# Sums over partitions as two fp32r passes, and matmul groups of the own tile moved one gate column later

## The chip, the cores and the metric

The kernel runs on the eight NeuronCores of one Trainium2 chip. The cores run the same program, each on its own window of the sequence, and exchange nothing. The metric is the device time of one execution in microseconds (us), which ends with the slowest core.

Each core has TensorE (PE, matmuls; its weight loads are listed as PEld), VectorE (DVE), ScalarE (ACT), GpSimd (POOL) and SyncE (SP, which here issues every DMA). Matmuls write PSUM banks.

## What is computed

One layer of an encoder trunk over x (1, 2048, 1024) in fp32. The parts that matter here:

```python
h = _rmsnorm(x, mix_norm)                       # needs sum over 1024 features of x*x, per token
z = h @ w_in                                    # split into u, v, q, f, i, og, gates
a = gelu(u) * mix(layernorm(gelu(v)))           # gMLP branch, blocks of 128 positions
# HGRN2 branch, per head (4 heads, 128 x 128 state), chunkwise:
#   o = A(q, k, decay) @ v + (q * exp(G)) @ state
#   state = exp(G_last) * state + (k * exp(G_last - G)).T @ v
b = _rmsnorm(o, norm_g) * silu(og)              # sum over the 128 rows of a head of o*o
y = sigmoid(gate_a) * (a @ w_br_gm) + sigmoid(gate_b) * (b @ w_br_hg)
x = x + y @ w_out
x = x + conv_ffn(_rmsnorm(x, ffn_norm))         # again a sum of squares per token
return _rmsnorm(x, final_norm)
```

## The kernel before

Features lie on partitions, tokens on the free axis. A core owns 256 tokens (W = 258 with a halo of two) and recomputes what the recurrence needs of the tokens before them: eight tiles of 256 tokens, of which the last (OWN = 7) is its own and tile 6 (PRE) the one before. Every large product is made in fp32r: each operand is split into a high part (fp32r, made by ACT with a Copy) and a low part (the remainder, made by DVE with a subtract), and `three` issues hi x hi and hi x lo for eight k-blocks (L1208, L1209) and then lo x hi for eight (L1215). That is 24 matmuls for a column of 128 outputs, called a unit below. A sum over partitions, by contrast, is a single plain fp32 matmul with an all-ones stationary operand; the trace shows each plain fp32 matmul as two MATMUL records.

Five instruction streams are written out by hand, one for each engine, and meet in semaphores; the order in the code is the order on the engine. The places that the change touches:

- **Tiles 1 to 7** (`for n in range(1, TILES)` in each stream). PE makes four forget columns (`forget_column(n, 0..3)`), the state update of the tile before (`update`, 16 records, L1353), two blocks of token-major values (`values`, 24 matmuls of 512 columns each, L1317 to L1319) and the flips (`flip_keys`: four transposes of 128 x 128 for two heads, L1332). In between stands `spread_sums(n + 1)` (L1246), the ones matmul over the sum of squares of the next tile. It starts a chain: ACT `root` (Sqrt) -> DVE `normalise` (Reciprocal and eight multiplies) -> ACT `upper_h` -> DVE `lower_h` (L779), whose h_lo the first column of tile n + 1 needs. `lower_h` marks two halves; k-blocks 0 to 3 need the first, 4 to 7 the second. Tiles 0 and 1 are scaled another way, so the first such chain is that of tile 2.
- **The own tile.** PE: `level(0..2)`, then the 16 gate columns `gate(n)` (one unit each, of the streamed weights U_GATE + n) with other work between them: `level(3..5)`, `level(6)`, the own state update (L1456), the mix of the gMLP branch (L1464 to L1466), the output o of the recurrence (L1477 to L1482) and the sum over o squared (L1490, three ones matmuls of 344 columns). DVE merges a level's scores by `merge(i)` (two COPY_PREDICATED, L1004); `level(i)` for i of 3 and more reuses a PSUM bank and waits for `merge(i - 3)`. ACT evaluates each gate and then splits the next weight unit: `behind(m)` makes w_hi of unit m + 4 (ACT, L421), and the `behind(m)` of DVE makes its w_lo (L725). Raw weights have three buffers, split weights four; SP loads a unit when the raw buffer is free.
- **Start of the ConvFFN.** DVE adds each output column into the residual and keeps a running sum of squares (`add_square`, L1087); PE makes up column 0 with weights and un-normalised rows, then the ones matmul over that sum (L1560), ACT takes the root (L643), DVE the reciprocal, and normalised rows are first needed by up column 5 (EARLY).

Of the kernel before, what the change touches and what calls it, by code (L numbers as in the profile page):

```python
# [10 lines left out]
P = 128  # L11
# [3 lines left out]
NH = 4  # L15
# [122 lines left out]
def build(nc, x_t, w_units, par, masks_in, ident_in, gm_wt, ln_b, gm_bs, out):  # L138
# [102 lines left out]
    o_sq = place("o_sq", [P, NH * W], F32, at_qk)  # L241
    y_hi = place("y_hi", [P, KD, W], F32R, arena)
# [47 lines left out]
    last_diag, last_spread, last_added = sem("last_diag"), sem("last_spread"), sem("last_added")  # L290
    h2_made, h2hi_made, h2lo_made = sem("h2_made"), sem("h2hi_made"), sem("h2lo_made")
# [118 lines left out]
    def _(act):  # L410
# [28 lines left out]

        def root(n):  # L440
# [94 lines left out]
        for n in range(1, TILES):  # L535
# [58 lines left out]
        for n in range(0, 4):  # L594
            gate(n)
# [10 lines left out]
        gate(5)  # L606
# [4 lines left out]
        for n in range(6, 11):  # L611
# [3 lines left out]
        for n in range(11, 2 * KD):  # L615
            gate(n)
# [19 lines left out]
        for c in range(KD):  # L636
# [3 lines left out]
            act.activation(hu_hi[:, c, :], res[:, c, :], ACT.Copy, scale=par_col(C_FFNN + c)).then_inc(hu_hi_made, 1)  # L640
        behind(U_OUT + KD - 1)
# [65 lines left out]
    def _(dve):  # L707
# [24 lines left out]
        def sum_squares(n):  # L732
# [6 lines left out]
            dve.tensor_tensor(h_f32[:, 0, :], h_f32[:, 0, :], h_f32[:, 1, :], ALU.add).then_inc(sum_made, 1)  # L739

# [137 lines left out]
        for n in range(1, TILES):  # L878
# [146 lines left out]
        behind(U_GATE + 2)  # L1025
# [12 lines left out]
        behind(U_GATE + 3)  # L1038
# [3 lines left out]
        behind(U_GATE + 5)  # L1042
# [47 lines left out]
        for c in range(KD):  # L1090
# [7 lines left out]
            add_square(outsq_made, outsum_made, c, slice(0, W))  # L1098
        behind(U_OUT + KD - 1)
# [102 lines left out]
    def _(pe):  # L1202
# [14 lines left out]

        def bank_free(n):
# [15 lines left out]
        def spread_sums(n):  # L1234
            pe.wait_ge(sum_made, n + 1)
            if n:
                pe.wait_ge(rms_made, n)
            if n < RAW_TILES:

                for b in range(BLK):  # L1240
# [5 lines left out]
            pe.matmul(bank[7][:, 0:T], ones[:, :], h_f32[:, 0, :], start=True, stop=True).then_inc(spread_done, 1)  # L1246
# [123 lines left out]
        for n in range(1, TILES):  # L1370
# [87 lines left out]
        gate(2)  # L1458
# [10 lines left out]
        gate(3)  # L1469
# [211 lines left out]
```

## Time and profile before

| what | value |
|---|---|
| median of 3 runs | 579.92 us (579.84, 579.92, 580.95) |
| profiled execution, device time | 581.75 us |
| its longest core span | 580.0 us (core 4) |
| spans of cores 0 to 7 | 576.8, 577.9, 577.0, 576.9, 580.0, 576.1, 577.3, 579.4 us |
| mean granted TensorE clock, cores 0 to 7 | 0.996, 0.995, 0.995, 0.997, 0.992, 0.997, 0.996, 0.992 |
| PE busy, core 4 | 97% of the span, 4240 MATMUL records |
| DVE, ACT, POOL busy, core 4 | 74%, 53%, 0% |
| DMA queue's share of 16 engines | 41.3% |

The profiled execution took 1.75 us more than its longest span; that lies around the instructions. Matmuls overlap in the array, so the time that one costs PE is read from the starts of successive records, not from a record's own length.

### The profile page before, as it was taken

The page shows a single profiled execution, that of the slowest core. Times are in us where ns is not written, and L with a number is a line of the kernel's source. Part 1 is how long each engine was busy: PE and PEld are TensorE (multiplying, and loading weights), DVE is VectorE, ACT ScalarE, POOL GpSimd, SP SyncE. Part 2 cuts the span into 40 slices and gives each one's busy share as a digit, 9 for nine tenths or more (in the row PEclk, how much of TensorE's full clock was granted, in tenths as well). Part 3 has the DMA queues.
Part 4 walks back from the last instruction along what each step waited for, and adds up shares of the span by engine and source line. Part 5 has one row for each costly group of instructions (what it writes and reads, how often), then busy time and mean ns, then how long its engine had stood idle before and what let it go on. Part 6 is the DMA issues. An engine that isn't in the chain of part 4 may idle for free.

```text
span 580.0 us, 10427 instructions; the slowest of 8 cores (576.1 to 580.0 us)
## 1 busy us (share of the span) xinstructions
PE 562.5 (97%) x4240; PEld 538.1 (93%) x4240; DVE 429.1 (74%) x768; ACT 307.4 (53%) x475; POOL 1.7 (0%) x8
## 2 busy tenths in 40 slices
PE   3999999999999999999899999999999999999995
PEld 2989889898989989989899999999999999999995
DVE  3699895876959465945756868789999888885552
ACT  4684554464635114436237554557776666666541
POOL 0000000000000000000000000000000000000000
PEclk9999999999999999999899999999999999999998
DMA  7953022030300002464232565565576555547641
GB/s 207 298 173 115 22 88 100 10 110 1 110 0 2 1 1 77 142 181 146 74 110 98 186 189 181 154 207 149 170 214 202 182 185 182 183 156 242 218 144 73
DMA packets 27712, 76.61 MB, mean 132 GB/s; under 512 B 2320, under 2 KB 10768, under 8 KB 27664
## 3 DMA queue, kind: packets, MB, share of 16 engines
q1 hardware_dynamic: 27664, 75.94, 41.3%
q8 instruction: 34, 0.56, 0.4%
q14 instruction: 14, 0.11, 0.1%
HBM read 74.88 MB, written 1.05 MB: 131 GB/s over the span
## 4 chain that ended last, share of the span: by engine, by line
PE 93%; DMA 3%; DVE 2%; ACT 1%; issue 1%; SPq 0%; DVEq 0%; ACTq 0%
PE bank L1209 22%; PE bank L1208 22%; PE bank L1215 22%; PE bank L1317 5%; PE bank L1319 5%; PE bank L1318 5%; PE bank L1353 2%; DMA x_in<-x_t 2%; PE bank L1332 1%; DMA raw<-w_units 1%; PE bank L1413 1%; PE bank L1411 1%; PE bank L1412 1%; PE bank L1427 1%; PE bank L1246 0%
## 5 line engine op out<-in xcount | busy, mean ns | idle before, releaser
L725 DVE TENSOR_TENSOR w_lo<-raw,w_hi 128x1024 fp32r<-128x1024 f32 x116 | 141.6, 1222 | 82.3 <-ACT w_hi L421 82.2
L421 ACT ACTIVATE w_hi<-raw 128x1024 fp32r<-128x1024 f32 x116 | 122.5, 1056 | 69.8 <-PE bank L1215 46.4
L1208 PE MATMUL bank<-h_hi,w_hi 128*128 128x258 f32 x528 | 129.8, 284 | 0.0
L1209 PE MATMUL bank<-h_lo,w_hi 128*128 128x258 f32 x528 | 129.0, 282 | 0.0
L1209 PEld LDWEIGHTS bank<-h_lo,w_hi 128*128 128x128 f32 x528 | 100.0, 189 | 0.2
L1208 PEld LDWEIGHTS bank<-h_hi,w_hi 128*128 128x128 f32 x528 | 99.8, 189 | 0.2
L1215 PE MATMUL bank<-h_hi,w_lo 128*128 128x258 f32 x528 | 74.1, 283 | 0.0
L1215 PEld LDWEIGHTS bank<-h_hi,w_lo 128*128 128x128 f32 x528 | 67.8, 189 | 0.0
L1208 PE MATMUL bank<-h_hi,res_hi 128*128 128x256 f32 x248 | 62.9, 292 | 0.0
L1209 PE MATMUL bank<-h_lo,res_hi 128*128 128x256 f32 x248 | 60.5, 282 | 0.0
L1209 PEld LDWEIGHTS bank<-h_lo,res_hi 128*128 128x128 f32 x248 | 47.4, 191 | 0.2
L1208 PEld LDWEIGHTS bank<-h_hi,res_hi 128*128 128x128 f32 x248 | 47.3, 191 | 0.2
L1317 PE MATMUL bank<-res_hi,h_hi 128*128 128x512 f32 x112 | 45.0, 401 | 0.0
L1319 PE MATMUL bank<-res_lo,h_hi 128*128 128x512 f32 x112 | 44.3, 395 | 0.0
L1318 PE MATMUL bank<-res_hi,h_lo 128*128 128x512 f32 x112 | 44.2, 395 | 0.0
L1209 PE MATMUL bank<-g_lo,w_hi 128*128 128x256 f32 x176 | 41.1, 276 | 0.0
L1208 PE MATMUL bank<-g_hi,w_hi 128*128 128x256 f32 x176 | 41.1, 276 | 0.0
L1132 DVE SCALAR_TENSOR_TENSOR conv<-bank,params,conv 128x256 f32<-128x256 f32 x78 | 37.6, 481 | 2.0 <-ACT conv L661 0.6
L1215 PE MATMUL bank<-h_hi,res_lo 128*128 128x256 f32 x248 | 34.4, 281 | 0.0
L1209 PEld LDWEIGHTS bank<-g_lo,w_hi 128*128 128x128 f32 x176 | 33.0, 188 | 0.0
L1208 PEld LDWEIGHTS bank<-g_hi,w_hi 128*128 128x128 f32 x176 | 33.0, 188 | 0.0
L489 ACT ACTIVATE i_tok<-bank 128x512 f32<-128x512 f32 x12 | 7.2, 598 | 46.8 <-PE bank L1319 46.8
(265 smaller groups left out, 1023.3 us busy)
## 6 DMA issues: line engine op xcount, KB each, us to landing
raw<-w_units SPq DMA_DIRECT2D x119, 512.0 KB, 3.8
x_in<-x_t SPq DMA_DIRECT2D x7, 1024.0 KB, 8.2
staged<-w_units SPq DMA_DIRECT2D x5, 512.0 KB, 11.8
x_in<-x_t SPq DMA_DIRECT2D x4, 256.0 KB, 9.1
out<-fin SPq DMA_DIRECT2D x4, 256.0 KB, 2.3
masks<-masks_in SPq DMA_DIRECT2D x1, 512.0 KB, 11.1
gm_w<-gm_wt SPq DMA_DIRECT2D x1, 256.0 KB, 15.0
lnb_row<-ln_b SPq DMA_DIRECT2D x1, 256.0 KB, 9.5
```

The lines of the kernel that those rows point to most:

```text
L421: act.activation(dst[:, :, :], src[:, :, :], ACT.Copy).then_inc(hi_made, 1)
L489: act.activation(i_tok[:, b, :], bank[2 + b][:, :], ACT.Copy, scale=tok_rms[:, 2 * n + 1, b:b + 1] if n < RAW_TILES else 1.0).then_inc(i_u ...
L725: dve.tensor_tensor(lo[:, :, :], place_of(u)[0][:, :, :], hi[:, :, :].bitcast(F32), ALU.subtract).then_inc(lo_made, 1)
L1132: op = dve.scalar_tensor_tensor(out=buf[:, :], in0=up_column(n)[:, tap:T + tap], scalar=par_col(C_CW + 2 * KF * tap + f + j * KF), in1=buf ...
L1208: pe.matmul(dst, hi[:, k, :], rhs_hi(k), start=first and n == 0, stop=False)
L1209: pe.matmul(dst, hi[:, k, :], rhs_lo(k), start=False, stop=False)
L1215: mm = pe.matmul(dst, lo[:, k, :], rhs_hi(k), start=False, stop=last and n == len(ks) - 1)
L1317: pe.matmul(dst, hi, res_hi[u][:, cols, :], start=k == 0, stop=False)
L1318: pe.matmul(dst, lo, res_hi[u][:, cols, :], start=False, stop=False)
L1319: mm = pe.matmul(dst, hi, res_lo[u][:, cols, :], start=False, stop=k == KD - 1)
L1332: mm = pe.transpose(bank[4 + g][:, i * P:(i + 1) * P], keys[:, h, b * P:(b + 1) * P], ident[:, :])
L1353: mm = pe.matmul(bank[6][:, cols], kd_tok[:, h, b * P:(b + 1) * P], i_tok[:, b, cols], start=b == 0, stop=b == BLK - 1)
```

## The change

Four things are edited.

1. Three kinds of ones matmul become two fp32r passes over a split sum. ACT copies the fp32 sum to an fp32r high part (`sum_hi`, `osq_hi`, `sumc_hi`), DVE subtracts to a low part (`sum_lo`, `osq_lo`, `sumc_lo`), and PE accumulates ones x hi and ones x lo. It concerns the sums of tiles 2 to 7, the three parts of o squared and the sum ahead of the ConvFFN. The ones matmuls of tiles 0 and 1, of the level diagonal and of the final norm stay as they were.
2. The flips of a tile stand together behind both blocks of values, and ACT copies both blocks of values before both flips.
3. `level(3..5)`, `level(6)` with the own state update, the mix and o each stand one gate column later on PE, and the sums over o squared behind `gate(6)`; ACT and DVE follow.
4. `spread_sums(2)` stands behind `update(0)` instead of inside forget column 3; for tiles 3 to 7 it stands inside forget column 2, behind its first 16 matmuls, instead of ahead of that column.

The core of the diff, first ACT in the tiles, in the own tile and ahead of the ConvFFN:

```diff
+        def upper_sum(n):
+
+            act.wait_ge(sum_made, n + 1)
+            act.activation(sum_hi[:, :], h_f32[:, 0, :], ACT.Copy).then_inc(sumhi_made, 1)
...
             sigmoids(n, 0)
+            if nxt and n > 1:
+                upper_sum(n + 1)
             sigmoids(n, 1)
             if n == 1:
+                upper_sum(2)
                 keys_copy(0, 1)
...
             values(n, 0)
+            values(n, 1)
             if n < OWN:
                 keys_copy(n, 0)
-            values(n, 1)
-            if n < OWN:
                 keys_copy(n, 1)
...
-        for n in range(0, 4):
+        for n in range(0, 5):
             gate(n)
...
-        gate(4)
+        act.wait_ge(osq_made, 1)
+        act.activation(osq_hi[:, :], o_sq[:, :], ACT.Copy).then_inc(osqhi_made, 1)
+        gate(5)
...
+        act.wait_ge(outsum_made, KD)
+        act.activation(sumc_hi[:, :], sum_c[:, :], ACT.Copy).then_inc(sumchi_made, 1)
         behind(U_OUT + KD - 1)
```

DVE in the same places:

```diff
+        def lower_sum(n):
+
+            dve.wait_ge(sumhi_made, n - RAW_TILES + 1)
+            dve.tensor_tensor(sum_lo[:, :], h_f32[:, 0, :], sum_hi[:, :].bitcast(F32), ALU.subtract).then_inc(sumlo_made, 1)
...
             if n > 1:
                 carry_state(n - 1)
+                if nxt:
+                    lower_sum(n + 1)
...
+                if n == 1 and h == 0:
+                    lower_sum(2)
...
         behind(U_GATE)
+        behind(U_GATE + 1)
         for i in range(3, 6):
             merge(i)
-        behind(U_GATE + 1)
+        behind(U_GATE + 2)
         merge(6)
...
+        dve.wait_ge(osqhi_made, 1)
+        dve.tensor_tensor(osq_lo[:, :], o_sq[:, :], osq_hi[:, :].bitcast(F32), ALU.subtract).then_inc(osqlo_made, 1)
+        behind(U_GATE + 5)
...
+        dve.wait_ge(sumchi_made, 1)
+        dve.tensor_tensor(sumc_lo[:, :], sum_c[:, :], sumc_hi[:, :].bitcast(F32), ALU.subtract).then_inc(sumclo_made, 1)
         behind(U_OUT + KD - 1)
```

PE in the tiles, at levels 3 to 6, at the sums over o squared and behind the first up column:

```diff
+            pe.wait_ge(sumlo_made, n - RAW_TILES + 1)
+            pe.matmul(bank[7][:, 0:T], ones_r, sum_hi[:, :], start=True, stop=False)
+            pe.matmul(bank[7][:, 0:T], ones_r, sum_lo[:, :], start=False, stop=True).then_inc(spread_done, 1)
-            pe.matmul(bank[7][:, 0:T], ones[:, :], h_f32[:, 0, :], start=True, stop=True).then_inc(spread_done, 1)
...
-            elif n + 1 < TILES:
-                spread_sums(n + 1)
-            forget_column(n, 2)
+            forget_column(n, 2, between=(lambda: spread_sums(n + 1)) if 1 < n < OWN else None)
...
-            forget_column(n, 3, between=(lambda: spread_sums(2)) if n == 1 else None)
+            forget_column(n, 3)
             if n == 1:
                 update(0)
+                spread_sums(2)
             for b in range(BLK):
                 values(n, b)
-                if n < OWN:
-                    flip_keys(n, b)
+            if n < OWN:
+                for g in range(BLK):
+                    flip_keys(n, g)
...
         gate(0)
+        gate(1)
         for i in range(3, 6):
             level(i)
-        gate(1)
+        gate(2)
         level(6)
...
-        pe.wait_ge(osq_made, 1)
+        pe.wait_ge(osqlo_made, 1)
         pe.wait_ge(a_made, 1)
         for i, b in enumerate(LEVEL_BANKS):
-            mm = pe.matmul(bank[b][:, 0:344], ones[:, :], o_sq[:, i * 344:(i + 1) * 344], start=True, stop=True)
+            cols = slice(i * 344, (i + 1) * 344)
+            pe.matmul(bank[b][:, 0:344], ones_r, osq_hi[:, cols], start=True, stop=False)
+            mm = pe.matmul(bank[b][:, 0:344], ones_r, osq_lo[:, cols], start=False, stop=True)
...
-                pe.wait_ge(outsum_made, KD)
-                pe.matmul(bank[0][:, 0:W], ones[:, :], sum_c[:, :], start=True, stop=True).then_inc(ffn_spread, 1)
+                pe.wait_ge(sumclo_made, 1)
+                pe.matmul(bank[0][:, 0:W], ones_r, sumc_hi[:, :], start=True, stop=False)
+                pe.matmul(bank[0][:, 0:W], ones_r, sumc_lo[:, :], start=False, stop=True).then_inc(ffn_spread, 1)
```

On PE, behind `level(2)`, the order before was as follows. L1445 flips the own keys, L1208 and L1215 begin and end a gate column (its left-out rows alternate between L1208 and L1209), and L1427 with q_right8, 16, 32 are levels 3 to 5, with q_right64 level 6.

```order
L1427 MATMUL bank7<-q_right4_161,k_first4_153 128x2x64 x4
L1445 MATMUL bank6<-ident_71,kp_142 128x128 x4
L1208 MATMUL bank1<-h_hi_65,w_hi0_52 128x258
...
L1215 MATMUL bank1<-h_hi_65,w_lo0_56 128x258 x8
L1427 MATMUL bank4<-q_right8_162,k_first8_154 128x2x64 x4
L1427 MATMUL bank5<-q_right16_163,k_first16_155 128x2x64 x4
L1427 MATMUL bank7<-q_right32_164,k_first32_156 128x2x64 x4
L1208 MATMUL bank0<-h_hi_65,w_hi1_53 128x258
...
L1215 MATMUL bank0<-h_hi_65,w_lo1_57 128x258 x8
L1427 MATMUL bank4<-q_right64_165,k_first64_157 128x2x64 x4
L1456 MATMUL bank6<-i_tok_109,k_tok_94 128x128 x4
```

In the changed program the same stretch of PE reads as follows (L1241 and L1248 are the column's lines now, L1464 a level, L1494 the own update).

```order
L1464 MATMUL bank7<-q_right4_165,k_first4_157 128x2x64 x4
L1482 MATMUL bank6<-ident_71,kp_146 128x128 x4
L1241 MATMUL bank1<-h_hi_65,w_hi0_52 128x258
...
L1248 MATMUL bank1<-h_hi_65,w_lo0_56 128x258 x8
L1241 MATMUL bank0<-h_hi_65,w_hi1_53 128x258
...
L1248 MATMUL bank0<-h_hi_65,w_lo1_57 128x258 x8
L1464 MATMUL bank4<-q_right8_166,k_first8_158 128x2x64 x4
L1464 MATMUL bank5<-q_right16_167,k_first16_159 128x2x64 x4
L1464 MATMUL bank7<-q_right32_168,k_first32_160 128x2x64 x4
L1241 MATMUL bank1<-h_hi_65,w_hi2_54 128x258
...
L1248 MATMUL bank1<-h_hi_65,w_lo2_58 128x258 x8
L1464 MATMUL bank4<-q_right64_169,k_first64_161 128x2x64 x4
```

Two gate columns (bank1 and bank0) now stand between level 2 and levels 3 to 5, where one stood, and the third column stands ahead of level 6.

On DVE, the rows from the third merge to the fifth were these before: L1004 is half a merge pair, L998 a marker, L725 the low part of a weight unit.

```order
L1004 COPY_PREDICATED scores_167<-masks_70,bank7 128x64x4 x2
L725 TENSOR_TENSOR w_lo0_56<-raw2_51,w_hi0_52 128x1024
L998 MEMSET scratch_75 128x1
L1004 COPY_PREDICATED scores_167<-masks_70,bank4 128x32x8 x2
L998 MEMSET scratch_75 128x1
L1004 COPY_PREDICATED scores_167<-masks_70,bank5 128x16x16 x2
L998 MEMSET scratch_75 128x1
L1004 COPY_PREDICATED scores_167<-masks_70,bank7 128x8x32 x2
L725 TENSOR_TENSOR w_lo1_57<-raw0_49,w_hi1_53 128x1024
```

They are now:

```order
L1031 COPY_PREDICATED scores_171<-masks_70,bank7 128x64x4 x2
L743 TENSOR_TENSOR w_lo0_56<-raw2_51,w_hi0_52 128x1024
L743 TENSOR_TENSOR w_lo1_57<-raw0_49,w_hi1_53 128x1024
L1025 MEMSET scratch_75 128x1
L1031 COPY_PREDICATED scores_171<-masks_70,bank4 128x32x8 x2
L1025 MEMSET scratch_75 128x1
L1031 COPY_PREDICATED scores_171<-masks_70,bank5 128x16x16 x2
L1025 MEMSET scratch_75 128x1
L1031 COPY_PREDICATED scores_171<-masks_70,bank7 128x8x32 x2
L743 TENSOR_TENSOR w_lo2_58<-raw1_50,w_hi2_54 128x1024
```

A second weight unit (w_lo1) is split ahead of the merges of levels 3 to 5, and a third (w_lo2) stands where w_lo1 stood.

Ahead of the ConvFFN, ACT's rows from the last output column to the root were these before: sq_c is the square of an output column, hu_hi the high part of its rows, w_hi3 the split of a later weight unit, rms the root.

```order
L634 ACTIVATE sq_c_117<-x_in_67 128x258
L640 ACTIVATE hu_hi_180<-x_in_67,params_68 128x258
L421 ACTIVATE w_hi3_55<-raw0_49 128x1024
L643 ACTIVATE rms_83<-bank0,eps_74 128x258
L421 ACTIVATE w_hi0_52<-raw1_50 128x1024
```

They are now:

```order
L650 ACTIVATE sq_c_119<-x_in_67 128x258
L656 ACTIVATE hu_hi_186<-x_in_67,params_68 128x258
L658 ACTIVATE sumc_hi_123<-sum_c_120 128x258
L428 ACTIVATE w_hi3_55<-raw0_49 128x1024
L661 ACTIVATE rms_83<-bank0,eps_74 128x258
L428 ACTIVATE w_hi0_52<-raw1_50 128x1024
```

The copy of the summed squares, which reads what DVE wrote last, stands ahead of the split of w_hi3. On DVE, sumc_lo stands in the same way ahead of w_lo3, directly behind the last addition to sum_c.

## Rows read from the trace of the kernel before

**Rows 1.** The page's head and chain: span, and shares of the chain by engine.

```profile
span 580.0 us, 10427 instructions; the slowest of 8 cores (576.1 to 580.0 us)
...
PE 93%; DMA 3%; DVE 2%; ACT 1%; issue 1%; SPq 0%; DVEq 0%; ACTq 0%
```

**Rows 2.** Spans and mean granted clock of two cores.

```profile
core 1: 577.9 us, clock 0.995
...
core 4: 580.0 us, clock 0.992
```

**Rows 3.** Timeline of PE, core 4, own tile: start, duration, engine, line, idle before.

```profile
276.80 1.11 PE L1215 MATMUL bank<-h_hi,w_lo 128*128 128x258 f32 x8
279.42 1.13 PE L1427 MATMUL bank<-q_right,k_first 128*128 128x128 f32 x8 [1.50 <-DVE scores L1004]
280.77 3.55 PE L1427 MATMUL bank<-q_right,k_first 128*128 128x128 f32 x16 [0.22 <-DVE scores L1004]
283.97 0.56 PE L1208 MATMUL bank<-h_hi,w_hi 128*128 128x258 f32 x1
```

**Rows 4.** Timeline of PE, core 1, ends of the same stretch.

```profile
276.31 1.12 PE L1215 MATMUL bank<-h_hi,w_lo 128*128 128x258 f32 x8
...
282.20 0.36 PE L1208 MATMUL bank<-h_hi,w_hi 128*128 128x258 f32 x1
```

**Rows 5.** Windows of core 4: PE busy (records), granted clock, DMA share, GB/s.

```profile
281.00:284.40 3.40, 3.40 (x18) 0.50 0.24 46
```

**Rows 6.** Timeline of DVE, core 4: the first merge, two instructions.

```profile
277.99 1.29 DVE L1004 COPY_PREDICATED scores<-masks,bank 128x256 f32<-128x256 uint32 x2
```

**Rows 7.** Timeline of PE, core 4: the ones matmul of tile 3, and what follows.

```profile
73.34 0.59 PE L1246 MATMUL bank<-h_f,ones 128*128 128x256 f32 x2
...
73.89 0.28 PE L1209 MATMUL bank<-h_lo,res_hi 128*128 128x256 f32 x1
74.01 0.28 PE L1208 MATMUL bank<-h_hi,res_hi 128*128 128x256 f32 x1
```

**Rows 8.** Timeline of PE, core 4: the sums over o squared.

```profile
308.39 1.90 PE L1490 MATMUL bank<-o_sq,ones 128*128 128x344 f32 x6
...
310.25 0.28 PE L1209 MATMUL bank<-h_lo,w_hi 128*128 128x258 f32 x1
```

**Rows 9.** Timeline of PE, core 4: a flip inside the values of tile 1.

```profile
59.43 0.60 PE L1332 MATMUL bank<-ident,keys 128*128 128x128 f32 x4
...
60.10 0.40 PE L1318 MATMUL bank<-res_hi,h_lo 128*128 128x512 f32 x1
60.33 0.39 PE L1319 MATMUL bank<-res_lo,h_hi 128*128 128x512 f32 x1
```

**Rows 10.** Timelines of ACT, DVE and PE, core 4, ahead of the ConvFFN.

```profile
385.55 0.42 ACT L634 ACTIVATE sq_c<-x_in 128x258 f32<-128x258 f32 x1 [1.12 <-DVE x_in L1092]
...
386.97 0.42 DVE L1087 TENSOR_TENSOR sum_c<-sum_c,sq_c 128x258 f32<-128x258 f32 x1
...
387.79 0.60 PE L1560 MATMUL bank<-sum_c,ones 128*128 128x258 f32 x2
```

**Rows 11.** Timelines, core 4: h_lo of tiles 2 and 3, and their first column.

```profile
63.55 2.35 DVE L779 TENSOR_TENSOR h_lo<-h_f,h_hi 128x1024 fp32r<-128x1024 f32 x2
...
65.81 0.37 PE L1208 MATMUL bank<-h_hi,res_hi 128*128 128x256 f32 x1
...
85.60 2.36 DVE L779 TENSOR_TENSOR h_lo<-h_f,h_hi 128x1024 fp32r<-128x1024 f32 x2
...
91.42 0.36 PE L1208 MATMUL bank<-h_hi,res_hi 128*128 128x256 f32 x1
```

**Rows 12.** Timelines, core 4: o squared, b_lo, and the first branch column.

```profile
303.96 1.07 ACT L602 ACTIVATE o_sq<-o_act 128x1032 f32<-128x1032 f32 x1
...
327.85 1.23 DVE L1060 TENSOR_TENSOR b_lo<-o_act,b_hi 128x1032 fp32r<-128x1032 f32 x1
...
338.70 0.28 PE L1208 MATMUL bank<-b_hi,w_hi 128*128 128x258 f32 x1
```

More of the change, by code:

```diff
@@ L203, in build @@
     h_f32 = place("h_f32", [P, KD, T], F32, at_x)
+    sum_hi, sum_lo = (place(n, [P, T], F32R, at_x + i * T * 4) for n, i in (("sum_hi", 2), ("sum_lo", 3)))
     back_hi, back_lo = (place(n, [P, KD, P], F32R, at_x + i * UNIT) for i, n in enumerate(("back_hi", "back_lo")))
@@ L207, in build @@
     y_f32 = [place(f"y_f32{i}", [P, W], F32, at_x + (4 + i) * COL) for i in range(2)]
+    sumc_hi, sumc_lo = (place(n, [P, W], F32R, at_x + i * COL) for i, n in enumerate(("sumc_hi", "sumc_lo")))
     arena = room(2 * RESIDENT * UNIT)
@@ L241, in build @@
     o_sq = place("o_sq", [P, NH * W], F32, at_qk)
+    osq_hi, osq_lo = (place(n, [P, NH * W], F32R, at_qk + (1 + i) * NH * COL) for i, n in enumerate(("osq_hi", "osq_lo")))
+    assert at_qk + 3 * NH * COL <= arena + 2 * RESIDENT * UNIT
     y_hi = place("y_hi", [P, KD, W], F32R, arena)
@@ L610, in _ @@
                            scale=1.0 / P).then_inc(orms_made, 1)
-        for n in range(6, 11):
+        for n in range(7, 13):
             gate(n)
@@ L614, in _ @@
         act.activation(b_hi[:, :, :], o_act[:, :, :], ACT.Copy).then_inc(bhi_made, 1)
-        for n in range(11, 2 * KD):
+        for n in range(13, 2 * KD):
             gate(n)
@@ L1024, in _ @@
         op.then_inc(state1_made, 1)
-        behind(U_GATE + 2)
+        behind(U_GATE + 3)
         dve.wait_ge(mix_done, 1)
@@ L1037, in _ @@
         dve.tensor_tensor(a_f32[:, :, :], a_f32[:, :, :], u_act[:, :, :], ALU.mult).then_inc(a_made, 1)
-        behind(U_GATE + 3)
         behind(U_GATE + 4)
+        dve.wait_ge(osqhi_made, 1)
+        dve.tensor_tensor(osq_lo[:, :], o_sq[:, :], osq_hi[:, :].bitcast(F32), ALU.subtract).then_inc(osqlo_made, 1)
+        behind(U_GATE + 5)
         dve.wait_ge(ahi_made, 1)
         dve.tensor_tensor(a_lo[:, :, :], a_f32[:, :, :], a_hi[:, :, :].bitcast(F32), ALU.subtract).then_inc(alo_made, 1)
-        behind(U_GATE + 5)
+        behind(U_GATE + 6)
         o_inv = o_sq[:, :].rearrange("p (h t) -> p h t", t=W)
@@ L1049, in _ @@
             if i < 2:
-                behind(U_GATE + 6 + i)
+                behind(U_GATE + 7 + i)
         then()
         step(dve.tensor_tensor(o_act[:, :, :], o_act[:, :, :], o_inv, ALU.mult))
-        behind(U_GATE + 8)
+        behind(U_GATE + 9)
         then()
@@ L1056, in _ @@
                                  op0=ALU.mult, op1=ALU.mult).then_inc(b_made, 1)
-        behind(U_GATE + 9)
         behind(U_GATE + 10)
+        behind(U_GATE + 11)
+        behind(U_GATE + 12)
         dve.wait_ge(bhi_made, 1)
         dve.tensor_tensor(b_lo[:, :, :], o_act[:, :, :], b_hi[:, :, :].bitcast(F32), ALU.subtract).then_inc(blo_made, 1)
-        for n in range(11, 2 * KD):
+        for n in range(13, 2 * KD):
             behind(U_GATE + n)
@@ L1216, in three @@
             return mm
+        ones_r = ones[:, :].bitcast(F32R)
         def bank_free(n):
@@ L1457, in _ @@
         mm.then_inc(own_upd_done, 1)
-        gate(2)
+        gate(3)
         pe.wait_ge(vn_made, 3)
@@ L1468, in _ @@
         mm.then_inc(mix_done, 1)
-        gate(3)
+        gate(4)
         pe.wait_ge(diag_merged, 1)
@@ L1484, in _ @@
         mm.then_inc(o_done, 1)
-        gate(4)
         gate(5)
-        pe.wait_ge(osq_made, 1)
+        gate(6)
+        pe.wait_ge(osqlo_made, 1)
         pe.wait_ge(a_made, 1)
         for i, b in enumerate(LEVEL_BANKS):
-            mm = pe.matmul(bank[b][:, 0:344], ones[:, :], o_sq[:, i * 344:(i + 1) * 344], start=True, stop=True)
+            cols = slice(i * 344, (i + 1) * 344)
+            pe.matmul(bank[b][:, 0:344], ones_r, osq_hi[:, cols], start=True, stop=False)
+            mm = pe.matmul(bank[b][:, 0:344], ones_r, osq_lo[:, cols], start=False, stop=True)
         mm.then_inc(osum_done, 1)
-        for n in range(6, 2 * KD):
+        for n in range(7, 2 * KD):
             gate(n)
```

7 lines of the change are left out of this document (5 added, 2 removed).

## The prediction

> **What bounds the kernel now.** I read the page's head and chain first, then the spans of the cores, then the timeline of PE by the starts of its records. The chain of work that ended last is PE for 93% of a 580.0 us span [rows 1], so time is won only where PE issues less or stops waiting; work of ACT and DVE counts only where PE ends up waiting for it. A fp32r matmul of 256 to 258 columns starts 0.12 us after the one before [rows 7]: a unit of 24 takes 2.9 us, and PE runs such units back to back nearly everywhere.
>
> The exception is the own tile. On core 4 the last eight matmuls of gate 0 start at 276.80, so the column ends near 277.76; level 3 starts at 279.42, and the row names DVE's merges as what it waited for. Levels 4 and 5 start at 280.77 and the next gate column at 283.97 [rows 3]. Eight level records take 1.13 us to the end of the last; less the 0.16 by which a record outlasts its slot (0.28 against 0.12, [rows 7]) and a little for the restart, I put a level at 0.9 and three at 2.7 us. From 277.76 to 283.97 are 6.2 us, so 3.5 us are lost. The granted clock says where part of it went: it is 0.50 (1.2 GHz) from 281.0 to 284.4 [rows 5], right behind that wait, and the sixteen records of levels 4 and 5 take 3.55 us where twice 1.13 less an overlap would be 2.0. So about 2.0 us are wait and 1.5 us are the lower clock. Core 1 shows the wait without the fall: 276.31 to 282.20 is 5.9, less 0.96 and 2.7, leaves 2.2 us [rows 4]. Core 4 ends at 580.0 and core 1 at 577.9 [rows 2].
>
> **The change, part by part.**
>
> *Levels behind two gate columns.* Level 3 waits for the first merge, which ends at 277.99 + 1.29 = 279.28 [rows 6]; PE's start at 279.42 shows 0.14 us from DVE to PE. With gate 1 ahead of it, PE comes to level 3 at 277.76 + 2.9 = 280.6, 1.2 us after the release. Level 4 comes 0.9 later, at 281.5, and was released for 280.77 before. The wait is gone, and with it what lowered the clock: -3.5 us on core 4, -2.2 on core 1. The cover is the 2.9 us of gate 1; without it the whole wait returns. What is late next: DVE now splits two weight units ahead of merges 3 to 5, and level 6 and the mix need those merges; but both also stand one unit (2.9 us) later on PE, while a split costs DVE 1.2, so I take no new wait there. The lower bound is that nothing is hidden (0 gain), the upper the full 3.5.
>
> *Ones matmuls in the tiles.* Before, the pair of fp32 records begins at 73.34, and the second matmul behind it at 73.89; with one slot of 0.12 for the matmul between, the pair costs 0.43 us [rows 7]. Two fp32r passes of 256 columns cost 2 x 0.12 = 0.24. That is 0.19 for each of six tiles: -1.2 us.
>
> *Sums over o squared.* Six fp32 records begin at 308.39, and the second matmul behind them at 310.25; less 0.12 they cost 1.74 us [rows 8]. The trace has no fp32r matmul of 344 columns. At 256 columns one costs 0.12, at 512 columns 0.23 [rows 9], so it lies between these; on the line between them it is 0.16, and six cost 0.95 (bounds 0.72 and 1.38). I take -0.8 us. The Trainium skill (TensorE: Matmul & The Clock Gate, section Back-to-back issue gap) gives N / 2.4 + 2.5 ns for a matmul at the full clock, which would be 0.146 for 344 columns and six for 0.88, so a sum 0.07 us lower. By that formula 256 columns would take 0.109 where the row has 0.12, so the trace disagrees by a tenth and I keep to the rows.
>
> Does PE now wait for osq_lo? o squared ends at 303.96 + 1.07 = 305.03 [rows 12]; the copy has the same shape and adds 1.07, the subtraction is of the shape of b_lo and adds 1.23, and 0.14 for the hand-over gives 307.5. PE comes at 308.39, since two gate columns stand between o and the sums in both orders. Slack 0.9, cost nothing. DVE holds U_GATE + 9 behind this wait; that unit is needed three columns later.
>
> *One gate fewer behind o.* b_lo ends at 327.85 + 1.23 = 329.1 and PE comes to the branch at 338.70, 9.6 us later [rows 12]. Now PE is there 2.9 + 0.8 earlier, and ACT and DVE have 1.07 and 1.23 more to do and one more unit split (about 2.3) ahead of it. Some 1 us of slack is left: nothing, but no longer much.
>
> *The sum ahead of the ConvFFN.* Here the change adds a wait. The last addition to sum_c ends at 386.97 + 0.42 = 387.39, and PE is there at 387.79, so 0.4 us was spare [rows 10]. Now ACT copies (0.42, as its row of 258 columns), DVE subtracts (0.42, as its row), then 0.14 to PE. With 0.03 for each of the two hand-overs between ACT and DVE (an estimate; these rows do not show it, bounds 0 and 0.14) the passes start at 388.43: PE waits 0.64 us (0.58 to 0.86). The two passes save 0.43 - 0.24 = 0.19. Net +0.45 us. Behind the copy ACT's split of w_hi3 and behind the subtraction DVE's w_lo3 are queued; normalised rows are first needed four units (11.6 us) on, so that costs nothing.
>
> *Flips together.* Four transposes begin at 59.43, and the second matmul of values behind them begins at 60.10; with 0.23 for the matmul between them, four cost 0.44, or 0.11 each [rows 9]. Eight in a row cost twice that. Worth 0, apart from when the copies are made: the update that reads them comes a whole column (24 matmuls, 2.8 us) later, which hides two copies.
>
> *Spread later.* For tile 2, h_lo ends at 63.55 + 2.35 = 65.90, and its second half is needed eight matmuls after 65.81, at 66.77 [rows 11]: 0.87 spare. DVE gets one subtraction more (0.42 at most), PE arrives 0.2 earlier, and 0.14 is the hand-over, so 0.1 is left: I take 0, with 0.3 as the upper bound. For tile 3 the same rows give 87.96 against 91.42 + 0.96 = 92.38, 4.4 us spare [rows 11]. There the spread comes sixteen matmuls (1.9 us) later and DVE's part 0.42: 2.3 us, hidden, and tiles 4 to 7 repeat it.
>
> **The sum**, on core 4 [rows 2]: 580.0 - 3.5 - 1.2 - 0.8 + 0.45 = 574.95. Core 1: 577.9 - 2.2 - 1.2 - 0.8 + 0.45 = 574.15. The profiled execution took 581.75, 1.75 us around its span, so 576.7 or 575.9. The median of the runs shown, 579.92, lies 1.83 us under the profiled execution; a slowest core like core 1 would give 577.9 + 1.75 = 579.65, so I take it that the fall of the clock was not in most of those runs, or less of it. From 579.92, core 1's changes (-3.75) give 576.2. Between these I forecast 576.4 us, 3.5 us (0.6%) faster.
>
> **Rivals.**
>
> *The added wait lowers the clock.* PE's wait at the ConvFFN (0.64) could do what the wait at level 3 did. That is 1.5 us by rows 3: 577.9. For it: the fall stood right behind a wait. Against it: that wait was twice as long, and core 1 had it without a fall. Chance 0.11.
>
> *The own tile only moves its wait.* If level 6, the mix or the branch now wait for DVE, which has one or two splits more ahead of each, the 2.2 us come back there, and what is left is 1.2 + 0.8 - 0.45: 578.4. For it: the slack at the branch shrinks from 9.6 to about 1 us. Against it: all of them stand a unit later on PE. Chance 0.13.
>
> *Slower: the later spread starves the tiles.* Copy, subtraction, root and normalise of tiles 3 to 7 form one chain through ACT and DVE in order; if it comes more than 4.4 us later, PE waits at the head of five tiles. It decides from 5.3 us late on, where 0.94 us a tile are lost and 576.4 + 5 x 0.94 = 581.1; at 6 us late it would be 576.4 + 5 x 1.6 = 584.4. Against it: I count 2.3 us. Chance 0.04.
>
> **Numbers.** Forecast 0.72, with its own range 575.2 to 577.6; the rivals 0.11, 0.13 and 0.04. The range 574.2 to 578.9 takes in the first two rivals, at the lower end a ConvFFN wait that stays away (-0.64) and a slowest core without the late start of core 4, at the upper end the tile-2 bound. About 0.2%, 1.2 us, is what a measurement can tell. Faster by more than that (under 578.8): forecast, first rival and a third of the second, 0.87. Within: 0.09. Slower: 0.04.
>
> **What would show it.** Right: no idle ahead of the level matmuls on any core; granted clock 1.00 between 270 and 300; the pair at the spread 0.24 wide; the six passes near 0.95; an idle of about 0.6 ahead of the first sumc pass; no wait at the first columns of tiles 2 to 7 or at the branch. Wrong: a wait of PE for DVE at L1494, the mix or the branch, a clock of 0.50 behind the ConvFFN wait, or fp32r ones passes that cost more than 0.12.

## The result, and the profile after

The changed kernel takes 576.62 us (median of 4 runs, 576.25 to 577.12); the kernel before, beside it, 579.92 (median of 3). A fourth run of the kernel before took 634.51 us, and slow executions like it, over 1.5% above the fastest of their kernel, are left out of every median and ratio here. The ratio is 0.9933, 95% interval 0.9912 to 0.9953: faster by 0.7% (0.6% by the two medians). The forecast was 576.4, with a range from 574.2 to 578.9. The profiled execution took 576.25, again 1.75 us around its longest span.

Head and chain of the page of the changed kernel; its slowest core is now core 1:

```profile
span 574.5 us, 10447 instructions; the slowest of 8 cores (572.3 to 574.5 us)
...
PE 96%; DMA 1%; DVE 1%; ACT 0%; issue 0%; DVEq 0%; SPq 0%; ACTq 0%
```

PE's share of the chain rose from 93% [rows 1] to 96%: what went was mostly waiting. The own tile on core 4, timeline of PE (start, duration, engine, line, idle before), answers to [rows 3]:

```profile
276.18 1.11 PE L1248 MATMUL bank<-h_hi,w_lo 128*128 128x258 f32 x8
277.13 2.84 PE L1464 MATMUL bank<-q_right,k_first 128*128 128x128 f32 x24
279.73 0.36 PE L1241 MATMUL bank<-h_hi,w_hi 128*128 128x258 f32 x1
```

All 24 records of levels 3 to 5 stand in one row without an idle, and take 2.60 us from 277.13 to 279.73; on the other seven cores they take 2.59, and the clock is 1.00 up to the tail on all eight. Windows of core 4 (PE busy, PEld, DVE, ACT, POOL with their records, then granted clock, DMA share, GB/s), where [rows 5] had a clock of 0.50:

```profile
276.00:282.00 6.00, 6.00 (x54) 6.00 (x54) 5.84 (x15) 2.48 (x4) 0.00 (x0) 1.00 0.31 89
282.00:300.00 18.00, 18.00 (x158) 18.00 (x158) 9.82 (x25) 5.65 (x10) 0.00 (x0) 1.00 0.38 118
```

The ones matmuls on core 4, timeline of PE: tile 3, which answers to [rows 7], the head of tile 2 with its h_lo on DVE [rows 11], and the sums over o squared [rows 8].

```profile
61.52 2.35 DVE L802 TENSOR_TENSOR h_lo<-h_f,h_hi 128x1024 fp32r<-128x1024 f32 x2
...
63.26 0.36 PE L1241 MATMUL bank<-h_hi,res_hi 128*128 128x256 f32 x1
...
72.67 0.29 PE L1282 MATMUL bank<-sum_hi,ones 128*128 128x256 f32 x1
72.79 0.28 PE L1283 MATMUL bank<-sum_lo,ones 128*128 128x256 f32 x1
72.91 1.11 PE L1248 MATMUL bank<-h_hi,res_lo 128*128 128x256 f32 x8
...
303.94 0.33 PE L1529 MATMUL bank<-osq_hi,ones 128*128 128x344 f32 x1
304.10 0.32 PE L1530 MATMUL bank<-osq_lo,ones 128*128 128x344 f32 x1
...
304.89 0.28 PE L1241 MATMUL bank<-h_hi,w_hi 128*128 128x258 f32 x1
```

Two passes in a tile take 72.91 - 72.67 = 0.24 us, the six over o squared 304.89 - 303.94 = 0.95. The place ahead of the ConvFFN on core 4 (DVE, ACT, PE) answers to [rows 10]:

```profile
378.88 0.42 DVE L1118 TENSOR_TENSOR sum_c<-sum_c,sq_c 128x258 f32<-128x258 f32 x1
379.34 0.42 ACT L658 ACTIVATE sumc_hi<-sum_c 128x258 fp32r<-128x258 f32 x1 [1.05 <-DVE sum_c L1118]
379.79 0.43 DVE L1131 TENSOR_TENSOR sumc_lo<-sum_c,sumc_hi 128x258 fp32r<-128x258 f32 x1 [0.49 <-ACT sumc_hi L658]
...
379.58 0.28 PE L1590 MATMUL bank<-hu_hi,w_lo 128*128 128x258 f32 x1
380.27 0.39 PE L1600 MATMUL bank<-sumc_hi,ones 128*128 128x258 f32 x1 [0.41 <-DVE sumc_lo L1131]
380.50 0.28 PE L1601 MATMUL bank<-sumc_lo,ones 128*128 128x258 f32 x1
380.62 0.28 PE L1241 MATMUL bank<-hu_hi,w_hi 128*128 128x258 f32 x1
```

PE would have gone on at 379.58 + 0.12 = 379.70 and starts at 380.27: the new wait is 0.57 us (the row's 0.41 counts from the end of a record that outlasts its slot by 0.16). PE's list of waits on core 4 (line, releaser, total, times, longest) has nothing else that is new; the first is the start of the program, the second its tail:

```profile
PE bank L1308 <- ACT res_hi L428: 8.9, 1, 8.9
...
PE bank L1628 <- DVE diag L1213: 0.8, 1, 0.8
...
PE bank L1600 <- DVE sumc_lo L1131: 0.4, 1, 0.4
```

**A finer measure.** Spans also hold the start, in which PE waits for the first weights. Up to PE's 151st record (in tile 1) the cores of these runs take 34.2 to 38.2 us whatever the kernel, and that alone makes 2.4 of the 7.4 us by which core 4's span fell. Kernels are compared below by the time from the start of PE's 151st record to that of its 4201st (in the last products of the ConvFFN). Every kernel here has 4,240 records, and these two are the same matmuls in each. The last column is the measured ratio to the kernel before on the same chip.

| kernel | 151st to 4201st record, least to most of 8 cores | device time | ratio to before (95%) |
|---|---|---|---|
| before | 528.55 to 531.54 | 579.92 | 1 |
| changed | 526.12 to 526.26 | 576.62 | 0.9933 (0.9912 to 0.9953) |
| changed, again | 526.14 to 526.30 | 577.03 | 0.9922 (0.9904 to 0.9940) |
| levels_only | 527.66 to 527.94 | 578.44 | 0.9945 (0.9928 to 0.9961) |
| norm_first | 527.64 to 527.72 | 578.42 | 0.9948 (0.9931 to 0.9964) |
| levels_back | 527.28 to 529.96 | 580.19 | 0.9973 (0.9962 to 0.9985) |
| flips_only | 528.93 to 532.00 | 581.75 | 1.0006 (0.9993 to 1.0019) |
| spread_early | 528.70 to 530.50 | 579.67 | 0.9988 (0.9973 to 1.0003) |
| sumc_fp32 | 525.65 to 525.78 | 576.56 | 0.9908 (0.9885 to 0.9931) |
| sumc_mid | 525.96 to 526.44 | 576.86 | 0.9916 (0.9898 to 0.9935) |
| sumc_best | 525.80 to 525.98 | 576.58 | 0.9916 (0.9898 to 0.9934) |
| long_wait | 527.48 to 529.20 | 579.05 (one run) | |
| longer_wait | 530.35 to 530.49 | 580.32 (one run) | |

Look at the spread over the cores: 3 us before, 0.14 us after. What the change took away was different on each core. Each row's second column is one profiled execution, and the kernel before was profiled on the first chip alone.

### The profile page after: what moved, and what is told of

It reads as the page before. It is cut to its first block, busy times and chain, and to the rows that moved or that the text cites. A ratio compares the mean times of both kernels' runs of the same rounds, so it can differ in the third digit from the quotient of the medians.

```text
span 574.5 us, 10447 instructions; the slowest of 8 cores (572.3 to 574.5 us)
## 1 busy us (share of the span) xinstructions
PE 557.5 (97%) x4240; PEld 534.4 (93%) x4240; DVE 432.4 (75%) x776; ACT 311.2 (54%) x483; POOL 1.7 (0%) x8
## 4 chain that ended last, share of the span: by engine, by line
PE 96%; DMA 1%; DVE 1%; ACT 0%; issue 0%; DVEq 0%; SPq 0%; ACTq 0%
PE bank L1241 23%; PE bank L1242 23%; PE bank L1248 23%; PE bank L1354 5%; PE bank L1356 5%; PE bank L1355 5%; PE bank L1390 2%; DMA raw<-w_units 1%; PE bank L1464 1%; PE bank L1369 1%; PE bank L1449 1%; PE bank L1448 1%; PE bank L1450 1%; PE bank L1308 0%; PE bank L1314 0%; PE bank L1310 0%
## 5 line engine op out<-in xcount | busy, mean ns | idle before, releaser
L1241 PE MATMUL bank<-h_hi,w_hi 128*128 128x258 f32 x528 | 129.3, 282 | 0.0
L1241 PEld LDWEIGHTS bank<-h_hi,w_hi 128*128 128x128 f32 x528 | 99.6, 189 | 0.1
L1248 PE MATMUL bank<-h_hi,w_lo 128*128 128x258 f32 x528 | 74.1, 282 | 0.0
L1248 PEld LDWEIGHTS bank<-h_hi,w_lo 128*128 128x128 f32 x528 | 67.7, 189 | 0.0
L1241 PE MATMUL bank<-h_hi,res_hi 128*128 128x256 f32 x248 | 61.5, 286 | 0.0
L1241 PEld LDWEIGHTS bank<-h_hi,res_hi 128*128 128x128 f32 x248 | 47.0, 190 | 0.0
L1241 PE MATMUL bank<-g_hi,w_hi 128*128 128x256 f32 x176 | 41.1, 276 | 0.0
L1248 PE MATMUL bank<-h_hi,res_lo 128*128 128x256 f32 x248 | 34.1, 279 | 0.0
L1241 PEld LDWEIGHTS bank<-g_hi,w_hi 128*128 128x128 f32 x176 | 33.0, 188 | 0.0
L1248 PEld LDWEIGHTS bank<-h_hi,res_lo 128*128 128x128 f32 x248 | 31.3, 188 | 0.0
```

The source lines that it names most:

```text
L1241: pe.matmul(dst, hi[:, k, :], rhs_hi(k), start=first and n == 0, stop=False)
L1248: mm = pe.matmul(dst, lo[:, k, :], rhs_hi(k), start=False, stop=last and n == len(ks) - 1)
```

## The experiments

### The moved levels alone, and everything but them

levels_only is the kernel before with the third edit alone, on PE:

```diff
         gate(0)
+        gate(1)
         for i in range(3, 6):
             level(i)
-        gate(1)
+        gate(2)
         level(6)
```

> The kernel before with the third edit alone (levels 3 to 6, state, mix and o a gate column later; all ones matmuls plain fp32). Theory A, the wait at the levels is a matter of order and gone by itself: level records follow gate 1 without an idle on all cores, granted clock 1.00 in that stretch, each core shorter by what it lost there (0.8 to 2.2 us, 3.5 on a core whose clock fell), device time 2.2 us under the kernel before, 577.7 (577.2 to 578.2). Theory B, the wait only moves: PE waits as long for DVE at level 6, the mix or the branch, and the time is 579.5 to 580.

PE on core 7, one of the two whose clock had fallen before:

```profile
280.35 1.12 PE L1217 MATMUL bank<-h_hi,w_lo 128*128 128x258 f32 x8
281.30 2.84 PE L1429 MATMUL bank<-q_right,k_first 128*128 128x128 f32 x24
```

No idle here, and clock 1.00 up to the tail on all cores. Seven cores take 2.59 or 2.60 us for the three levels. Core 1 takes 2.87: level 4 still comes 0.21 us late there, which a row of 24 records does not show, as a record outlasts its slot. Over the records, cores are shorter than before by 0.9 (core 5) to 3.9 us (core 7) and now agree within 0.3. Theory A holds but for that rest on core 1. The device time of 578.44 is 0.7 above the 577.7 expected, but the kernel before took 581.79 on that chip, so the gain was larger than expected, 0.55%.

levels_back is the changed kernel with just this edit undone.

> The changed kernel with the third edit undone (levels, state, mix and o where they were; fp32r passes kept). Theory A, the two gains add up: the passes alone give -1.2 - 0.8 + 0.45 = -1.55 us, so 578.4 (577.9 to 578.9), and the level waits of 0.8 to 2.2 us are back on every core, with a clock of 0.50 behind them on some. Theory B, the fp32r sums had shortened DVE's way to the merges as well or the passes gain nothing: no wait at the levels and 576.6, or 579.9.

The ratio 0.9973 is -1.57 us of 581.79, where -1.55 was expected. The waits are back: a slot ahead of level 3 exceeds the usual one by 0.51 (core 6) to 1.69 us (core 0). On core 0 the clock fell behind it. First that line of its list of waits:

```profile
PE bank L1462 <- DVE scores L1031: 1.7, 2, 1.5
```

and then the window behind that wait, at a clock of 0.50:

```profile
279.90:283.10 3.20, 3.20 (x17) 3.20 (x16) 2.94 (x10) 0.00 (x0) 0.00 (x0) 0.50 0.24 45
```

So the two gains add up, and the split sums do not take the level wait away.

### Why the wait differs from core to core

flips_only has the own tile of the kernel before, and the second edit:

```diff
                 values(n, b)
-                if n < OWN:
-                    flip_keys(n, b)
+            if n < OWN:
+                for g in range(BLK):
+                    flip_keys(n, g)
```

> The kernel before with the second edit alone (flips of a tile together, copies of values first). Theory A, it is worth nothing: eight transposes in a row cost what twice four cost, and the update's wait for the copies is hidden by a column, so the tiles take the same time within 0.1 us and the total is that of the kernel before. Theory B, the transposes profit from standing together or the later copies make the update wait: 0.1 us or more for each tile, 0.7 us in all, to one side or the other.

From the 151st to the 1501st record, which lies ahead of the own tile's levels, the median core takes 198.43 us against 198.45 before, and the ratio includes 1: worth nothing. But its trace shows where the level wait comes from. Core 5 lost 2.50 us ahead of level 3, core 6 only 0.84. ACT and PE of core 5:

```profile
268.11 1.06 ACT L421 ACTIVATE w_hi<-raw 128x1024 fp32r<-128x1024 f32 x1 [1.33 <-DMA raw<-w_units]
...
272.05 1.06 ACT L421 ACTIVATE w_hi<-raw 128x1024 fp32r<-128x1024 f32 x1 [2.41 <-DMA raw<-w_units]
...
279.24 1.13 PE L1427 MATMUL bank<-q_right,k_first 128*128 128x128 f32 x8 [2.34 <-DVE scores L1003]
```

and of core 6:

```profile
266.81 1.06 ACT L421 ACTIVATE w_hi<-raw 128x1024 fp32r<-128x1024 f32 x1 [0.44 <-DMA raw<-w_units]
...
269.93 1.06 ACT L421 ACTIVATE w_hi<-raw 128x1024 fp32r<-128x1024 f32 x1 [0.70 <-DMA raw<-w_units]
...
277.18 1.13 PE L1427 MATMUL bank<-q_right,k_first 128*128 128x128 f32 x8 [0.68 <-DVE scores L1003]
```

ACT waits for raw weights, and PE's loss follows the second of these waits: 2.41 us and 2.50 on core 5, 0.70 and 0.84 on core 6. It does so on every core of the three profiles with one gate column ahead of level 3 (before, flips_only, levels_back): on these 24 cores ACT waits 0.23 to 2.41 us for that unit, and PE loses 0.09 to 0.16 us more than that ahead of level 3. Behind that split stand the root for the LayerNorm on ACT and w_lo, the normalisation of v_tok and all merges on DVE. norm_first tests this: the kernel before, PE untouched, only these two splits behind what they delayed.

```diff
             column(COL_U + h, u_act[:, h, :], ACT.Gelu)
-            behind(U_U + h)
+            if h < 2:
+                behind(U_U + h)
...
         act.activation(spreads[:, 0, :], moments[:, :, 1], ACT.Sqrt, bias=eps[:, 0:1]).then_inc(std_made, 1)
+        behind(U_U + 2)
+        behind(U_U + 3)
...
-        for m in range(NH):
+        for m in range(2):
             behind(U_U + m)
...
         for i in range(3):
             merge(i)
+        behind(U_U + 2)
+        behind(U_U + 3)
         behind(U_GATE)
```

> The kernel before with PE's order untouched. Only the last two weight splits of the u columns, which wait for raw weights, stand later: on ACT behind the root for the LayerNorm, on DVE behind the first three merges. Theory A, the level wait is no matter of slow merges: DVE comes late to them because it stands behind splits whose raw units land late, so the wait at level 3 goes here as well, on all cores, with the fall of the clock, and the time is 577.7 as with the levels moved. Theory B, the merges themselves are too slow for one gate column: 0.4 to 0.8 us of the wait stay on all cores, and more at level 6.

ACT and PE on core 1:

```profile
273.01 0.30 ACT L580 ACTIVATE spreads<-moments,eps 128x3 f32<-128x3 f32 x1
273.22 1.99 ACT L421 ACTIVATE w_hi<-raw 128x1024 fp32r<-128x1024 f32 x2
...
277.86 1.12 PE L1220 MATMUL bank<-h_hi,w_lo 128*128 128x258 f32 x8
278.81 2.84 PE L1432 MATMUL bank<-q_right,k_first 128*128 128x128 f32 x24
```

With one gate column ahead, as before, the levels now run without an idle on all eight cores (2.59 or 2.60 us), and the kernel gains what levels_only gains (527.64 to 527.72 against 527.66 to 527.94). Theory A: the merges are fast enough; DVE came late to them, because of transfers that land at another time on each core. Why a transfer lands later on one core than on another is not shown.

### The later spread

spread_early is the changed kernel with the fourth edit undone.

```diff
+            elif n + 1 < TILES:
+                spread_sums(n + 1)
-            forget_column(n, 2, between=(lambda: spread_sums(n + 1)) if 1 < n < OWN else None)
+            forget_column(n, 2)
...
-            forget_column(n, 3)
+            forget_column(n, 3, between=(lambda: spread_sums(2)) if n == 1 else None)
             if n == 1:
                 update(0)
-                spread_sums(2)
```

> The changed kernel with the fourth edit undone: the spread of tile 2 inside forget column 3 again, those of tiles 3 to 7 ahead of column 2. Theory A, the later place is the price of the split sums: in the changed kernel sum_lo of tile 2 ends 1.9 us and that of tile 3 0.1 us after PE would come to the old place, so with 0.07 to 0.14 for the hand-over PE waits about 2.0 us in tile 1 and 0.2 us in each of five tiles, 3 us in all, 579.6. Theory B, the spread could have stayed, since ACT and DVE come to the sum earlier when PE asks earlier: no wait, 576.6.

PE on core 1:

```profile
50.09 0.28 PE L1242 MATMUL bank<-h_lo,res_hi 128*128 128x256 f32 x1
52.25 0.36 PE L1282 MATMUL bank<-sum_hi,ones 128*128 128x256 f32 x1 [1.88 <-DVE sum_lo L762]
```

52.25 - 50.09 - 0.12 = 2.04 us for tile 2; tile 3 loses 0.25, tiles 4 to 6 lose 0.16 each, tile 7 nothing. In the median core 2.7 us over the records. Theory A, with tiles 4 to 7 a little cheaper than expected. On core 6 the clock fell as well, right behind that wait, and its records take 530.50. The fourth edit, costed at nothing, is what makes the first one pay in the tiles, where that one gains 1.1 us.

### The sum ahead of the ConvFFN

sumc_fp32 goes back to one plain fp32 matmul there:

```diff
-                pe.wait_ge(sumclo_made, 1)
-                pe.matmul(bank[0][:, 0:W], ones_r, sumc_hi[:, :], start=True, stop=False)
-                pe.matmul(bank[0][:, 0:W], ones_r, sumc_lo[:, :], start=False, stop=True).then_inc(ffn_spread, 1)
+                pe.wait_ge(outsum_made, KD)
+                pe.matmul(bank[0][:, 0:W], ones[:, :], sum_c[:, :], start=True, stop=True).then_inc(ffn_spread, 1)
```

> The changed kernel with the sum ahead of the ConvFFN as one plain fp32 matmul again. Theory A, the split there costs more than it saves: PE's 0.57 us wait is gone, the pair takes 0.43 instead of 0.24, so spans are 0.4 us shorter, 576.2. Theory B, the wait is given back later by something else that is late there: spans as in the changed kernel, 576.6.

0.46 us less over the records in the median core (0.4 expected), the shortest of all kernels here, though its device time (576.56) can't be told from the changed kernel's. This part of the first edit was a loss. The changed kernel itself ran once more, on the chip of norm_first and sumc_best:

> The changed kernel itself, beside the others of this call. Theory A: 576.6 as at first, granted clock 1.00 up to the tail on every core, the 0.57 us wait ahead of the ConvFFN's sum the only new one. Theory B, the gain of 0.7% was one of that chip: another ratio to the kernel before here.

It came out as theory A has it (577.03, the same 0.57 us wait on every core, no other new one above 0.1).

sumc_mid keeps the split and hides its wait, by placing both passes behind the first six matmuls of up column 1 (PE's line below); DVE's split for up column 5 moves ahead of the last two rows as well:

```diff
+                if early and n == 3:
+                    early()
                 pe.matmul(dst, hi[:, k, :], rhs_hi(k), start=first and n == 0, stop=False)
```

> The changed kernel with the two passes over the ConvFFN's sum behind the first six matmuls of up column 1 (0.72 us later) and DVE's split for up column 5 ahead of the last two rows. Theory A, the wait of 0.57 us is covered by these six: no idle ahead of the passes, 0.57 to 0.65 us less than the changed kernel, 576.0. Theory B, what follows is as late as before: PE waits at up column 5 for its weights or rows and the time stays 576.6.

The wait ahead of the passes is gone, but a new one stands in up column 8 (core 1):

```profile
402.77 0.28 PE L1245 MATMUL bank<-h_lo,w_hi 128*128 128x258 f32 x1
403.26 0.98 PE L1251 MATMUL bank<-h_hi,w_lo 128*128 128x258 f32 x6 [0.21 <-DVE w_lo L743]
```

403.26 - 402.77 - 0.12 = 0.37 us. This is nearer to theory B, though the wait stands in column 8 and not 5: of 0.6 about 0.2 is left in the median core. sumc_best then makes that split earlier on ACT and DVE:

```diff
-            if 0 < f < KF - 1:
+            if f == 0:
+                behind(U_UP + 4)
+            elif 1 < f < KF - 1:
                 behind(U_UP + 2 * f + 2)
```

> As sumc_mid, and the splits of the unit for up column 8 made one step earlier on ACT and DVE, in the time in which they wait for each other. Theory A, PE's 0.38 us wait inside up column 8 in sumc_mid came from that split alone: no idle there either, every core 0.67 us under the changed kernel over the same records, 575.9. Theory B, the next split or the taps are late in its place and 0.2 to 0.4 us come back.

The idle in column 8 is gone, and one stands ahead of column 9 (core 1; the eight matmuls from 402.70 end their slots at 403.66):

```profile
402.70 1.13 PE L1255 MATMUL bank<-h_hi,w_lo 128*128 128x258 f32 x8
403.90 0.39 PE L1248 MATMUL bank<-h_hi,w_hi 128*128 128x258 f32 x1
```

0.24 us, and the matmul behind it 0.10 more: theory B again, 0.3 in place of 0.67 gained. Copy and subtraction stand on the chain through root, reciprocal and taps, and with the passes moved PE waits a few columns later in both orders tried. sumc_fp32, whose chain lacks them, has no such wait. That this chain is what holds columns 8 and 9 is argued from the order, not shown.

### Does a wait lower the clock?

In long_wait and longer_wait the copy of sum_c is made four and seven times (the same values):

```diff
-        act.activation(sumc_hi[:, :], sum_c[:, :], ACT.Copy).then_inc(sumchi_made, 1)
+        for i in range(4):
+            if i:
+                act.wait_ge(sumchi_made, i)
+            act.activation(sumc_hi[:, :], sum_c[:, :], ACT.Copy).then_inc(sumchi_made, 1)
```

> The changed kernel with the copy of the ConvFFN's sum made four times over, one after the other (the same values), so that PE waits 1.8 to 2.0 us there in place of 0.57. Theory A, a wait of that length lowers the granted clock on some cores wherever it stands: 0.50 for 3.4 us behind it on two or three of the eight, which cost 1.4 us more than the others. Theory B, the fall belongs to the own tile's levels: the clock stays 1.00 on all cores and each is just 1.3 us longer.

> The same with seven copies, so that PE waits about 3.2 us. Theory A (wait length decides): the clock falls on all eight cores, or nearly. Theory B (the place decides): it falls on none.

Windows of long_wait, the wait and what follows, on core 0:

```profile
380.00:383.30 3.30, 1.54 (x13) 1.33 (x12) 0.95 (x3) 2.87 (x6) 0.00 (x0) 1.00 0.48 161
383.50:386.80 3.30, 3.30 (x17) 3.30 (x17) 3.25 (x4) 1.35 (x3) 0.00 (x0) 0.50 0.46 156
```

and on core 2:

```profile
380.00:383.30 3.30, 1.54 (x13) 1.33 (x13) 1.16 (x3) 2.44 (x5) 0.00 (x0) 1.00 0.49 161
383.50:386.80 3.30, 3.30 (x30) 3.30 (x29) 3.25 (x3) 1.43 (x2) 0.00 (x0) 1.00 0.31 89
```

The same wait of 1.93 us, the same work; in the second window core 0 issues 17 matmuls where core 2 issues 30. Cores 0, 1 and 3 fell and take 529.02 to 529.20 over the records, the other five 527.48 to 527.61: 1.5 us for the fall, besides 1.36 for the wait. At 3.27 us (longer_wait) all eight fell, as here on core 0:

```profile
384.00:387.00 3.00, 3.00 (x16) 3.00 (x16) 2.96 (x4) 1.13 (x2) 0.00 (x0) 0.50 0.37 117
```

Theory A: a wait of PE does this at the ConvFFN too, and with a longer wait on more cores (none of eight at 0.57, three at 1.93, all at 3.27). The length alone does not decide: at 1.93 us five cores kept their clock.

## Why the prediction was right, and where it was not

| step | predicted, us | measured, us | from |
|---|---|---|---|
| level wait, core 4 / core 1 | -3.5 / -2.2 | -3.8 / -2.0 | levels_only against before, records |
| ones matmuls of the tiles | -1.2 | -1.1 | 151st to 1501st record: 198.45 before, 197.34 changed |
| sums over o squared | -0.8 | -0.78 | 1.74 [rows 8] less 0.95, and the stretch around |
| sum ahead of the ConvFFN | +0.45 | +0.5 | changed against sumc_fp32 |
| flips, later spread | 0, 0 | 0.0, 0 | flips_only; no wait in the changed kernel |

*Levels.* Mechanism and size were right on both cores. The step named DVE's merges as what PE waits for, as the row did; it did not go on to why they start so late, which the rows of flips_only and norm_first show to be raw weights that land late. That step would have told that the wait varies from run to run, and that one more column of cover is not a guarantee. In sumc_mid, whose levels stand as in the changed kernel, ACT waits 2.58 us for that unit on core 1, and PE still loses 0.35 us ahead of level 4:

```profile
270.18 1.06 ACT L428 ACTIVATE w_hi<-raw 128x1024 fp32r<-128x1024 f32 x1 [2.58 <-DMA raw<-w_units]
...
278.81 1.35 PE L1467 MATMUL bank<-q_right,k_first 128*128 128x128 f32 x10 [0.19 <-DVE scores L1031]
```

Level 4 was counted as released early enough, from one core of one execution. Both cures together, norm_first and the moved levels, were not run.

*The clock.* I took it that the fall was missing in most runs of before, or less of it. The clock of the three runs beside the prediction is not on record. On the chips of the experiments before took 581.79, 581.19 and 579.98, and in 9 of 15, 8 of 16 and 4 of 12 of these runs some core has a mean clock of 0.993 or less, as cores 4 and 7 have in the profiled execution (0.992). That points to a fall in about half of its runs, so the gain depends on how often it comes: it is 0.78% on the chip of the changed kernel's second measurement.

*fp32r passes.* 0.24 a tile and 0.95 for six of 344 columns were met. The Trainium skill (TensorE: Matmul & The Clock Gate, section Back-to-back issue gap) has N / 2.4 + 2.5 ns as the gap of an isolated matmul at the full clock, by which an estimate for these six is 0.88 us; the trace has 0.95, so the line between the rows of 256 and 512 columns was the better guide.

*ConvFFN.* Here two sizes were off and cancelled. The wait came out as 0.57, not 0.64: DVE to PE took 0.05 us (380.22 to 380.27), not 0.14. And the two passes cost 0.35, not 0.24 (380.62 - 380.27), because the first one behind a wait took 0.23 (380.27 to 380.50). Rival 1 (the wait lowers the clock) did not come true at 0.57 us, but long_wait shows that its mechanism is real.

*Slacks.* osq_lo ends at 302.93 on core 4 and PE comes at 303.94: 1.0, or 0.9 less the hand-over of 0.14, as counted. At the head of tile 2, h_lo ends at 63.87 and its second half is needed at 64.28: 0.4, or 0.3 less the hand-over, where 0.1 was counted. The step "some 1 us of slack is left" at the branch was mis-sized, as these rows of DVE and PE show:

```profile
301.70 1.23 DVE L1068 TENSOR_TENSOR osq_lo<-o_sq,osq_hi 128x1032 fp32r<-128x1032 f32 x1 [6.05 <-ACT osq_hi L618]
...
325.70 1.23 DVE L1091 TENSOR_TENSOR b_lo<-o_act,b_hi 128x1032 fp32r<-128x1032 f32 x1
...
330.60 0.29 PE L1241 MATMUL bank<-b_hi,w_hi 128*128 128x258 f32 x1
```

b_lo ends at 326.93 and PE comes at 330.60, 3.7 us later. The prediction put the copy and the subtraction of o squared (1.07 and 1.23) into this stretch, but both end before PE comes to the passes and so delay nothing behind them: from the first pass to the end of b_lo are 22.99 us, 2.3 more than before (20.69), where 4.6 more were counted. Rivals 2 and 3 found no wait.

*The sum.* -5.05 on core 4 was -5.25 over the records (531.49 to 526.24), and -3.75 on core 1 was -3.74 (529.98 to 526.24). The 576.4 lies 0.2 under the median; starts of the cores differ by more than that, so a match as close as this is in part luck, as is that the two sizes at the ConvFFN cancel.

## What to carry to other kernels

Where a row says that PE waits for a merge, follow the merging engine back to what it waited for itself; here a transfer two engines away, and an order in which nothing urgent stands behind a split that is needed three columns later cured it as well as the moved matmuls did. A plain fp32 matmul is worth splitting into two passes only if the copy and the subtraction find time that nobody waits for: it paid in the tiles (once the spread stood later) and at o squared, and lost 0.46 us ahead of the ConvFFN. Compare by the same two records on every core when starts scatter by more than the effect.

## What the runs showed of the hardware

The clock falls to 0.50 for 3.41 us behind some waits of PE, on some cores and not on others; what sets these cores apart is not shown here. Over all traces here, start and tail aside: behind waits of 0.4 to 1.6 us on no core, at 1.66 to 1.69 on three and at 1.79 and 1.82 on none of the two, at 1.93 on three of eight, at 2.04 to 2.07 on one of eight in spread_early and on the one core in flips_only, at 2.50 on the one there, at 3.27 on eight of eight (on core 3 it begins 0.2 us ahead of the wait's end). Such a fall costs 1.5 us. And a pass behind a wait takes 0.1 us more than its slot of 0.12 (0.23 for the first pass at 380.27); behind plain fp32 records the first one takes 0.08 more (0.20 at 63.26, behind the flips).
